# The last tile of a fused pooling and attention layer, drained in an order of its own

### Which function is being tuned?

```python
h = modulate(rms_norm(x, norm_pre_g), shift, scale)
xa, ga, q, k, v, gb, gm = split_columns(h @ w_in)
y_a = pool_mixer(xa, pool_w, pool_scale) * silu(ga)
y_b = attend(q, k, v) * silu(gb)          # windowed, plus 256 context keys
g = sigmoid(gm)
merged = g[..., :D] * (y_a @ w_branch_a) + g[..., D:] * (y_b @ w_branch_b)
out = merged @ w_out
y = x + gate * rms_norm(out, norm_post_g)
```

### What does the change do?

Periods 64 and 65 are replaced by `finish()`. It issues all gates and merges of tile 63 (t), then the output product of tile 62 (t - 1), then the turn of tile 63's merged row in two halves, on TensorE against the identity and with a ScalarE copy each, into a free `hT` buffer, and then the output product of tile 63. The residual of tile 63 is taken from the input buffer `xt`, which still holds its rows; the two halves of the output row are each stored by a DMA of its own. `turn_pe` takes the list of its blocks, and `out_mm` the source of its stationary side.

```diff
--- before.py
+++ after.py
@@ -519,12 +519,12 @@
         def turn(dst, src, rd, wr, sem):
             E("sp", lambda e: e.dma_start(out=dst, in_=src, transpose=True), reads=rd, writes=wr, dma_sem=dsem(sem))
 
-        def turn_pe(src, rds):
+        def turn_pe(src, rds, ks=range(8)):
             pb, pbb = next_bank()
             tp = pb[:].bitcast(BF16)
-            for k in range(8):
+            for k in ks:
                 E("pe", lambda e, k=k: e.transpose(out=tp[:, k * 128:(k + 1) * 128], in_=src[:, k * 128:(k + 1) * 128], identity=ident[:]),
-                  reads=rds[k] + [bf("ident")], writes=[pbb], inc=(k == 7))
+                  reads=rds[k] + [bf("ident")], writes=[pbb], inc=(k == ks[-1]))
             return tp, pbb
 
         def norm_mod(dst, nm, j, src=None, srcb=None, also=False, ks=range(8)):
@@ -823,16 +823,53 @@
                 tp, tpb = turn_pe(mg, [[bf(f"mg{c // 4}")] for c in range(8)])
                 E("act", lambda e: e.activation(out=view(mgT, 0, [[1, 1024]]), in_=tp, func=AF.Copy), reads=[tpb], writes=[bf("mgT")])
 
+        def turn_mg_half(h):
+            tp, tpb = turn_pe(mg, [[bf(f"mg{c // 4}")] for c in range(8)], ks=range(4 * h, 4 * h + 4))
+            E("act", lambda e: e.activation(out=view(hT[TT % NH], h * 512, [[1, 512]]), in_=tp[:, h * 512:(h + 1) * 512], func=AF.Copy),
+              reads=[tpb], writes=[bf(f"hT{TT % NH}_{k}") for k in range(4 * h, 4 * h + 4)])
+
+        def last_evac(t, so):
+            slot = (norms_n[0] - 1) % 2
+            xt, xb = xs_[slot], bf(f"xt{slot}")
+            for nb in range(2):
+                s, sb_ = so[nb]
+                E("dve", lambda e, nb=nb, s=s: e.scalar_tensor_tensor(out=xt[:, nb * 512:(nb + 1) * 512], in0=s[:], scalar=small[:, 6:7],
+                                                                    in1=xt[:, nb * 512:(nb + 1) * 512], op0=ALU.mult, op1=ALU.add),
+                  reads=[sb_, bf("r2"), xb], writes=[bf(f"xl{nb}")])
+                E("sp", lambda e, nb=nb: e.dma_start(out=y_d[t // NT, (t % NT) * 128:(t % NT + 1) * 128, nb * 512:(nb + 1) * 512],
+                                                     in_=xt[:, nb * 512:(nb + 1) * 512]),
+                  reads=[bf(f"xl{nb}")], writes=[bf(f"xl{nb}")], dma_sem=dsem(f"d_yl{nb}"))
+
+        def finish():
+            t = TT - 1
+            load_res(t - 1)
+            tm0 = gm(t, 7)
+            tm1 = gm(t, 8)
+            u = A_mm(tm0, 0)
+            B_mm(tm1, 0, u)
+            tm0 = gm(t, 9)
+            tm1 = gm(t, 10)
+            u = A_mm(tm0, 1)
+            B_mm(tm1, 1, u)
+            so = [out_mm(t - 1, 0), out_mm(t - 1, 1)]
+            out_stat(t - 1)
+            turn_mg_half(0)
+            out_evac(t - 1, so)
+            turn_mg_half(1)
+            so = [out_mm(t, nb, hT[TT % NH], f"hT{TT % NH}") for nb in range(2)]
+            out_stat(t)
+            last_evac(t, so)
+
         def load_res(t):
             E("sp", lambda e: e.dma_start(out=xr[:], in_=x_d[t // NT, (t % NT) * 128:(t % NT + 1) * 128, :]), writes=[bf("xr0"), bf("xr1")] + (EARLY if t == 0 else []),
               dma_sem=dsem("d_xr"))
 
-        def out_mm(t, nb):
+        def out_mm(t, nb, src=mgT, nm=None):
             pb, pbb = next_bank()
             for k in range(8):
-                E("pe", lambda e, k=k: e.matmul(out=pb[:, :], lhsT=mgT[:, k, :], rhs=Wo[:, k, nb * 512:(nb + 1) * 512],
+                E("pe", lambda e, k=k: e.matmul(out=pb[:, :], lhsT=src[:, k, :], rhs=Wo[:, k, nb * 512:(nb + 1) * 512],
                                                 start=(k == 0), stop=(k == 7)),
-                  reads=[bf("mgT"), bf("wmf1")], writes=[pbb], inc=(k == 7))
+                  reads=[bf(f"{nm}_{k}") if nm else bf("mgT"), bf("wmf1")], writes=[pbb], inc=(k == 7))
             E("act", lambda e: e.activation(out=ttmp[:], in_=pb[:, :], func=AF.Square, accum_out=small[:, 3 + nb:4 + nb]),
               reads=[pbb], writes=[bf("ttmp"), bf(f"ss2_{nb}")])
             s, sb_ = next_scr()
@@ -1026,8 +1063,9 @@
         weights_d()
         gb(0, 0)
         gb(0, 1)
-        for p in range(0, TT + 2):
+        for p in range(0, TT):
             period(p)
+        finish()
 
         tr.final_wait("sp", [k for k in dma_sems if k.startswith("d_y")])
         print("sbuf remaining", nc.sbuf_bytes_remaining, {e: len(tr.ops[e]) for e in ENGINES})
```

### What did one profiled run look like?

One profiled execution on the slowest core, in us unless ns is written; L12 is line 12 of the kernel. 1 busy time (PEld: TensorE's weight loads), 2 busy tenths in 40 slices (PEclk: granted clock), 3 DMA queues, 4 the chain that ended last, 5 costly groups with the idle time before them and its releaser, 6 DMA issues.

```text
span 2293.9 us, 64471 instructions; the slowest of 8 cores (2288.1 to 2293.9 us)
## 1 busy us (share of the span) xinstructions
PE 2201.3 (96%) x22928; PEld 1321.8 (58%) x23304; DVE 1446.8 (63%) x3896; ACT 1196.3 (52%) x2323; POOL 730.9 (32%) x852
## 2 busy tenths in 40 slices
PE   5789999999999999999999999999999999999997
PEld 1456565565565656556556565655655656565563
DVE  0456666666666666666666666666666666666664
ACT  1255556455555555655644555565565555556542
POOL 0222333333233233233323323323332332332331
PEclk9799999999999999999999999999999999999999
DMA  9991322332232332333233223323322322322222
GB/s 245 225 177 45 80 75 70 77 84 71 68 89 70 73 80 73 73 77 83 71 69 98 70 73 80 72 73 77 81 74 68 89 71 72 80 75 71 68 60 64
DMA packets 235358, 194.41 MB, mean 85 GB/s; under 512 B 198548, under 2 KB 206868, under 8 KB 232488
## 3 DMA queue, kind: packets, MB, share of 16 engines
q1 hardware_dynamic: 232600, 169.24, 29.0%
q0 software_dynamic: 2448, 21.04, 4.9%
HBM read 125.54 MB, written 33.56 MB: 69 GB/s over the span
## 4 chain that ended last, share of the span: by engine, by line
PE 92%; DMA 3%; issue 2%; DVE 1%; ACT 1%; POOL 0%; SPq 0%; another core or an unknown queue 0%; DVEq 0%; POOLq 0%; ACTq 0%
PE pb L573 30%; PE pb L580 23%; PE pb L833 10%; PE pb L812 9%; PE pb L740 7%; PE pb L766 6%; PE pb L804 5%; DMA s_PT<-x 2%; PE pb L354 1%; DMA s_ropet<-rope 1%; ACT s_PT L743 0%; DVE s_yb L775 0%; DMA s_mgT<-s_mg 0%; PE pb L526 0%
## 5 line engine op out<-in xcount | busy, mean ns | idle before, releaser
L573 PE MATMUL pb<-s_W,s_hT 128*128 128x512 bf16 (+1 forms) x3387 | 739.9, 363 | 10.6 <-issue 0.3
L743 ACT ACTIVATE s_PT<-pb 128x512 bf16<-128x512 f32 x1264 | 652.3, 603 | 74.8 <-PE pb L740 73.9
L580 PEld LDWEIGHTS pb<-s_hT,s_W 128*128 128x128 bf16 x9216 | 525.4, 98 | 105.9 <-issue 83.2
L580 PE MATMUL pb<-s_hT,s_W 128*128 128x128 bf16 x9216 | 572.3, 220 | 1.6 <-issue 0.5
L573 PEld LDWEIGHTS pb<-s_W,s_hT 128*128 128x128 bf16 x3584 | 338.1, 98 | 309.5 <-issue 1.7
L793 ACT ACTIVATE s_Tm<-pb 128x512 bf16<-128x512 f32 x256 | 152.9, 597 | 389.6 <-PE pb L573 273.3
L645 DVE TENSOR_TENSOR s_scr<-pb,s_ropet 128x512 f32<-128x512 f32 x256 | 165.0, 686 | 143.9 <-PE pb L580 143.4
L612 POOL TENSOR_TENSOR s_kT<-s_scr 128x128 bf16<-128x128 f32 x128 | 93.5, 731 | 474.6 <-DVE s_scr L609 450.0
L816 POOL TENSOR_TENSOR s_mg<-s_ub,s_scr 128x512 bf16<-128x512 f32 x128 | 162.3, 1268 | 250.7 <-DVE s_scr L797 250.7
L833 PE MATMUL pb<-s_wmf,s_mgT 128*128 128x512 bf16 x1024 | 234.4, 382 | 5.9 <-DMA s_mgT<-s_mg 5.9
L775 DVE SCALAR_TENSOR_TENSOR s_yb<-pb,s_small,s_Gb 128x64 bf16<-128x64 f32 x1024 | 220.2, 278 | 28.4 <-DVE s_small L772 1.3
(11 more groups left out here) (111 smaller groups left out, 2163.8 us busy)
## 6 DMA issues: line engine op xcount, KB each, us to landing
s_xr<-x SPq DMA_DIRECT2D x64, 512.0 KB, 3.7
y<-s_xr SPq DMA_DIRECT2D x64, 512.0 KB, 2.6
s_xt<-x SPq DMA_DIRECT2D x62, 512.0 KB, 3.9
s_W<-w_in POOLq DMA_DIRECT2D x10, 1024.0 KB, 34.1
s_ropet<-rope SPq DMA_DIRECT2D x64, 128.0 KB, 2.1
s_wmf<-w_mod SPq DMA_DIRECT2D x2, 2048.0 KB, 14.0
s_W<-w_mod SPq DMA_DIRECT2D x2, 2048.0 KB, 27.7
s_wmf<-w_mod POOLq DMA_DIRECT2D x2, 2048.0 KB, 22.6
```

The source lines that it names most:

```text
L573: E("pe", lambda e, k=k: e.matmul(out=pb[:, c0:c0 + n], lhsT=h[:, k, :], rhs=W[:, wblk, k, c0:c0 + n], start=(k == 0), stop=(k == 7)), rea ...
L580: E("pe", lambda e, c=c, k=k: e.matmul(out=pb[:, c * 128:(c + 1) * 128], lhsT=W[:, wblk, k, c * 128:(c + 1) * 128], rhs=h[:, k, :], start= ...
L743: E("act", lambda e, g=g: e.activation(out=PT[:, jb, g, :], in_=banks[g][0][:, :], func=AF.Exp, scale=0.125), reads=[banks[g][1]], writes= ...
```

### How fast was the old version?

| what | value |
|---|---|
| time, median of 3 | 2293.69 us (2293.57 to 2294.12) |
| profiled execution, its own time | 2295.81 us |
| its span, slowest core (core 0) | 2293.9 us |
| spans of the 8 cores | 2288.1 to 2293.9 us |
| TensorE busy | 2201.3 us (96%) |
| VectorE, ScalarE, GpSimd busy | 1446.8, 1196.3, 730.9 us |
| store of y, 512 KB, issue to landing | 2.6 us |

### Faster or slower?

The edit hardly moved the run time (-0.36%).

| | before | after |
|---|---|---|
| time, median | 2293.57 us | 2285.58 us |
| ratio of the times, 95% interval | | 0.9964 (0.9954 to 0.9974) |
| profiled execution, its own time | 2295.81 us | 2285.58 us |
| spans of the 8 cores | 2288.1 to 2293.9 us | 2279.7 to 2282.5 us |
| TensorE busy, core 2 | 2231.7 us (97%) | 2228.9 us (98%) |

The kernel is 8.0 us faster by the medians, 0.36% by the ratio. The forecast was 2284.2 us with a range of 2282.3 to 2287.4.

A forecast was written before the change was run, and what follows sets the result against it. The prediction took a serial chain at the span's end, with TensorE idle or slow, as the bound. Filled wait 1.3, gap about 4.7, clock 2.9 and tail 0.6 sum to 9.5 us less: 2284.2 us, range 2282.3 to 2287.4.

The forecast's parts named there:

- earlier start of the last product: End of the span, output product of tile 63: 1.3 us from a filled wait and about 4.7 from a gap.
- the clock: Output product of tile 63: after only about 1 us of idleness it runs at full clock, 2.9 us less.
- the tail: After the last product: 6.9 us loses some 0.6, as the last store has half the bytes and starts earlier.
- the filled wait: TensorE's 1.32 us wait for ya in tile 63's gates: a second gate product fills it, 1.3 us less.
- the closed gap: TensorE's 5.76 us idleness ahead of the last product: tile 62's product runs there, about 4.7 us less.
- on all cores alike: Whole kernel: the sum of 9.5 us less was claimed equally for every core.
- strongest rival: Clock falls to half from the second gate half on, doubling 13.7 us of TensorE work: 2298 us; slower had chance 0.01.
- milder form: Clock drops for the last output product alone: about 2287.3 us; no separate chance given.

### Why was the prediction right, and which terms were mis-sized?

**What made the kernel faster.** The main cause is the new order: the output product of tile 62 was moved behind the merges of tile 63, so that TensorE works while the last merged row is finished and turned, and a second gate product fills the 1.32 us wait for the pooled input. With this order, the last row still turned by the DMA and the last store halved, the kernel took 2285.46 us; with the whole change it took 2285.58, and before 2293.57 us. In the traces of that kernel the drain, from the first pool-gate matmul of tile 63 to the end of the span, is 7.6 us shorter in the mean over the cores than before: 5.5 from the earlier start of the last product and 1.7 from its clock, together 7.1 and both the order's, and the rest from the halved store. Turning the last row on TensorE adds 0.5 us to that (mean drain of 29.6 instead of 30.1 us) and nothing that the times can tell: it gains 0.7 at the start and 0.4 by the clock, and the tail is 0.6 longer.

**The earlier start of the last product.** The forecast had the product starting 5.9 us earlier, from the filled wait and the closed gap together. Measured against the start of the drain it starts 6.2 us earlier, on every core. The step held, and in its parts: the forecast had the merged row whole 16.1 us into the drain and the product of tile 62 at its end at 17.6 us, and on core 6 they came at 16.2 and 17.5 us. The forecast took the turn on TensorE and the order as one thing, though. The product starts 3.2 us earlier with the turn alone, 5.5 us earlier with the order alone, and 6.2 us with both: they cover the same wait, so their gains don't add up. The turn gives so little on top because it queues behind the product that covers the wait. The merged row was whole at 2269.19 us and TensorE free at 2270.44; then the copy of the first half waited for a Square on ScalarE.

**The clock.** The forecast said that with only about 1 us of idleness the last product would run at full clock, and that this was worth 2.9 us. The mechanism held: the wait was 0.97 us, the granted clock 1.00, and the product 3.61 us on all eight cores. With filler matmuls in the wait of the kernel before and nothing else changed, the product fell from 5.15 to 6.52 us down to 3.61 us and the drain by 2.1 us. The size was off. The 2.9 us came from core 0, where the product took 6.52 us, the longest of the eight; the mean was 5.70 us, and the term is 2.1 us. For the same reason the forecast's gain "on all cores alike" didn't come: the clock brought 1.5 us on one core and 2.9 on another. The Trainium skill, in "TensorE: Matmul & The Clock Gate" (What's actually happening), says that throttled is the default state and activity lifts it. By that rule the filler should keep the clock up, and the trace agrees: 0.55 over the product behind a 5.76 us wait, and 1.00 behind the same wait filled.

**The tail.** The forecast took 0.6 us off the tail for a last store of half the size that starts earlier. That step failed: the tail grew from 6.9 to 7.1 us. Halving does help. With one whole store the drain of the changed kernel was 29.95 instead of 29.6 us, and in the kernel with the new order and a DMA transpose, where nothing slowed the last stores, the tail was 6.5 us. But it brings 0.3 to 0.5 us and not 0.6, and the last store doesn't start earlier: only the first half does. The second is issued 1.60 us after the final VectorE operation began, and the whole store of before 1.49. The GpSimd operation ahead of it starts about 0.06 us later. The larger part is the landing. The last store took 2.5 to 2.8 us for 256 KB, as long as the 512 KB of before (2.6), where the kernel with the DMA transpose needed 2.1 us. The forecast had no term for this.

The Trainium skill, in "DMA: Bandwidth & Descriptors" (Anatomy of one DMA), gives a DMA that GpSimd issues a fixed part of about 2 us and a part by bytes. Worked out from its figures, an estimate, 256 KB less would save 0.6 us. The stores here are issued by SyncE, and 256 KB less saved 0.4 to 0.5 us of landing, near that.

**The sum.** 9.5 us were forecast: 6.0 for the start, 2.9 for the clock, 0.6 for the tail. The drain shows 6.2, 2.1 and -0.2, together 8.1, and the times show 8.0. The forecast's strongest rival, a clock at half from the second gate half on (2298 us), did not come about: the granted clock was 1.00 on all eight cores from the gates to the start of the last product, and that took 3.61 us on all of them. Its milder form, a drop for the last product alone (2287.3 us), was nearer than it seemed. With a wait of 2.1 to 2.2 us instead of 0.97 us, in the kernel with the new order and a DMA transpose, two of eight cores did drop. The errors of the clock and the tail, 0.8 us each, have the same sign, and only the start's 0.2 us offset them. The measured time is inside the range because its upper end left room for losing the whole clock term.

**What stays open.** Why some stores land about 0.5 us later. Of the six kernels, the three that turn the last row on TensorE have slow last stores, but the turn isn't the common factor: with the new order and a DMA transpose, which adds a transfer, the slowness falls on the store of tile 62 (3.0 to 3.1 us instead of 2.6), and the last stores take 2.1 us. In all six it falls on the core's 477th DMA issue (with the filler matmuls on five cores of eight). No kernel was run with a transfer more or less for this alone, so the place among the transfers fits the traces, but it was argued from them and not tested, and its cause is unknown. It is also open whether a faster way to the copy, say tile 63's half copies ahead of the Square on ScalarE, would shorten the 2.67 us between merged row and product.

### What carries over to other kernels?

At the end of a software pipeline, hold back one independent piece of work and put it into the last dependent wait: here 3.6 us of TensorE work behind the merges, and the gate products ahead of it, brought 7.1 of the 8.1 us, with the DMA transpose left in place. Making the dependent step itself faster and covering it are two ways to the same microseconds, so price the second only on what the first leaves. Take a clock term from all cores, not from the slowest one, and measure drains from a common event on each core instead of comparing spans.

### What did the runs show of the hardware that was not expected?

- The length of the wait doesn't alone decide whether TensorE's clock falls. Behind 5.8 us all eight cores fell to about half (product 5.15 to 6.52 us); behind 2.1 to 2.2 us, in the kernel with the new order and a DMA transpose, two of eight did (5.30 us), and behind about 2.1 us with four small transposes after it, in the kernel with the order of before and TensorE's turn, one of eight; behind 0.97 us none.
- The fall can come after the wait is over. On core 0 of the kernel with the new order and a DMA transpose the clock was 1.00 all through the 2.14 us wait, and it fell about 1.3 us into the product, which then took 5.30 instead of 3.61 us. On core 5, with the same 5.30 us, it was at half from the product's first matmuls and came back within it.
- A transfer's landing went with its place among the core's DMAs, as far as six traces can show that. The 477th issue was slow in all six kernels, whatever it carried: a 512 KB store took 3.0 to 3.1 us instead of 2.6, and two 256 KB stores one behind the other took 2.2 to 2.5 and 2.5 to 2.8 us instead of 2.1 (2.2 on one core). The last DMA transpose of the kernel before, at the same place, took 3.2 to 3.3 us where those ahead of it took 3.1, though with the filler matmuls three of eight cores had 3.1 there too. The 421st issue, a 512 KB store, took 3.3 us everywhere.
